# A hybrid encoder layer: states and rotation in front of attention, scans between its steps, q projections between the SSM output tiles

**Profiler page.** One profiled execution on the slowest core, in us unless ns is written; L12 is line 12 of the kernel. 1 busy time (PEld: TensorE's weight loads), 2 busy tenths in 40 slices (PEclk: granted clock), 3 DMA queues, 4 the chain that ended last, 5 costly groups with the idle time before them and its releaser, 6 DMA issues. The chain is left out here.

```text
span 1061.6 us, 20298 instructions; the slowest of 8 cores (1050.0 to 1061.6 us)
## 1 busy us (share of the span) xinstructions
PE 873.0 (82%) x7400; PEld 488.9 (46%) x7400; DVE 541.9 (51%) x967; ACT 370.5 (35%) x590; POOL 351.9 (33%) x303
## 2 busy tenths in 40 slices
PE   1557786588788777565869999999999999999997
PEld 1234443334434435433436665445556445666543
DVE  7989795455856837637312232542223363223255
ACT  5556336344456457244241231211122112113120
POOL 2589121380272361451400023431005142002243
PEclk9968897678779889787879999999999999999999
DMA  9773707921804404107569994219865315866021
GB/s 239 170 169 84 139 21 156 183 43 79 200 21 147 113 26 144 63 26 228 154 139 238 236 201 81 80 59 205 156 101 92 72 74 140 157 101 100 6 75 80
DMA packets 52592, 127.30 MB, mean 120 GB/s; under 512 B 9360, under 2 KB 25488, under 8 KB 52496
## 3 DMA queue, kind: packets, MB, share of 16 engines
q0 software_dynamic: 16592, 45.91, 27.7%
q1 hardware_dynamic: 35904, 80.09, 22.8%
HBM read 143.10 MB, written 30.10 MB: 163 GB/s over the span
## 5 line engine op out<-in xcount | busy, mean ns | idle before, releaser
L1914 PE MATMUL BIG<-d_hT,d_wgu 128*128 128x256 bf16 (+1 forms) x1376 | 233.0, 328 | 6.7 <-DVE d_actT L2017 6.7
L1914 PEld LDWEIGHTS BIG<-d_hT,d_wgu 128*128 128x128 bf16 x1376 | 135.4, 98 | 97.3 <-issue 8.0
L1926 PE MATMUL d_down<-d_wdn,d_actT 128*128 128x512 bf16 x792 | 171.4, 379 | 0.0
L2017 DVE TENSOR_TENSOR d_actT<-BIG,d_sgq 128x512 bf16<-128x512 f32 (+1 forms) x88 | 49.0, 558 | 169.7 <-PE BIG L1914 157.4
L1926 PEld LDWEIGHTS d_down<-d_wdn,d_actT 128*128 128x128 bf16 x792 | 77.5, 98 | 92.8
L1914 PE MATMUL ACC<-d_hT,d_wgu 128*128 128x256 bf16 (+1 forms) x688 | 118.0, 325 | 0.5 <-DVE d_actT L2017 0.5
L2042 POOL DMA_DIRECT2D d_wgu<-w_gate_up x62 | 33.0, 533 | 255.7 <-PE BIG L1914 167.3
L1945 ACT ACTIVATE d_sgq<-BIG 128x512 bf16<-128x512 f32 (+1 forms) x88 | 43.0, 490 | 169.1 <-PE BIG L1914 161.5
L580 PE MATMUL ACC<-tT,w_inb 128*128 128x512 bf16 (+1 forms) x288 | 80.2, 437 | 22.1 <-ACT tT L960 8.0
L1914 PEld LDWEIGHTS ACC<-d_hT,d_wgu 128*128 128x128 bf16 x688 | 67.2, 98 | 44.8 <-issue 1.0
L562 PE MATMUL TP<-identb,xb 128*128 128x128 bf16 x416 | 39.8, 258 | 57.3 <-ACT xb L931 38.4
(11 more groups left out here) (208 smaller groups left out, 1306.9 us busy)
## 6 DMA issues: line engine op xcount, KB each, us to landing
d_wgu<-w_gate_up POOLq DMA_DIRECT2D x66, 512.0 KB, 7.1
z_sc<-xr SPq DMA_DIRECT2D x18, 512.0 KB, 4.7
d_r1q<-z_sc SPq DMA_DIRECT2D x18, 512.0 KB, 12.5
xt<-xprev SPq DMA_DIRECT2D x16, 512.0 KB, 9.2
xt<-xmain SPq DMA_DIRECT2D x16, 512.0 KB, 7.0
xr<-xmain SPq DMA_DIRECT2D x16, 512.0 KB, 11.6
y_main<-d_yo SPq DMA_DIRECT2D x16, 512.0 KB, 2.6
wdn_bf<-w_down POOLq DMA_DIRECT2D x11, 512.0 KB, 11.5
```

The lines of the kernel that those rows point to most:

```text
L1914: ins = pe.matmul(gu_bank(u, g)[:, 0:cn], lhsT=wgu[b][:, kt, g * 128:(g + 1) * 128], rhs=hT[p % 2][:, kt, c0:c0 + cn], start=kt == 0, stop ...
L1926: ins = pe.matmul(dnb[h][:], lhsT=actT[:, j, n * 128:(n + 1) * 128], rhs=wdn[:, j, h * 512:(h + 1) * 512], start=j == 0, stop=j == NJ - 1)
L2017: dv.tensor_tensor(out=actT[:, j, c0:c0 + cn], in0=gu_bank(u, 1)[:, 0:cn], in1=sgq[u % 2][:, 0:cn], op=ALU.mult).then_inc(am, 1)
```

**Old kernel.**

| | before |
|---|---|
| time, median of 3 runs | 1057.66 us (1056.21 to 1058.02) |
| profiled execution: time | 1063.18 us |
| its span, slowest core (4) | 1061.6 us |
| spans of the 8 cores | 1050.0 to 1061.6 us |
| busy: TensorE, VectorE | 873.0 us (82%), 541.9 us (51%) |
| busy: ScalarE, GpSimd | 370.5 us (35%), 351.9 us (33%) |
| TensorE busy / granted clock, 300 to 350 us | 43.8 of 50 us / 0.89 |
| the same, 350 to 400 | 36.1 / 0.83 |
| 400 to 450 | 31.8 / 0.86 |
| 450 to 500 | 30.8 / 0.84 |
| 500 to 550 | 30.8 / 0.72 |
| 550 to 600 | 50.0 / 1.00 |

**Reference program.**

```python
proj = x @ w_in                                   # x: LayerNorm_in of the input, width 1024
q, k, v, u = jnp.split(proj, [512, 640, 768], -1) # 8 q heads, 2 kv heads of 64; u is 512 wide
a = window_attention(q, k, v)                     # chunks of 64, own chunk + 2 before, with sinks
# SSM: 32 groups, each one complex diagonal state of 64
h_t = a_bar * h_{t-1} + B_bar u_t                 # associative scan over positions
y = Re(C h) + d_skip * u
y = gelu(y);  s = y * sigmoid(y @ w_glu + b_glu)
h = LN1(alpha * x + concat(a, s) @ w_out)
g, up = jnp.split(h @ w_gate_up, 2, -1)           # 2816 each
y = LN2(alpha * h + (silu(g) * up) @ w_down)
```

**Change tried.**

- TensorE does `states` and the first mix tile ahead of a strip's first scores, and each attention step then has the mix tile after its own (the last step has none).
- VectorE does `rotate` ahead of attention, its sums behind the first z1, a scan half in steps 0 and 2 and a turn half in steps 1 and 3. The layer norm statistics of z1 move to steps 0 and 2. For strip 8 the rotation is ahead, the scan behind attention.
- After attention the u projections of the next strip come first, then each tile of `ssm_out` is followed by one q projection, and k and v stand beside `glu`. The GELUs stand each behind the copy of one q projection.
- The turned h no longer has a tile of its own (`hTb`): it is written into `tT`, which also holds the turned x, so the writes of x wait for the store of h.
- GpSimd does the residual of two tiles, the roots of the input norm, the residual of the other two, and then the casting loads; the loads of the first feed-forward weights wait for the last projection by its new place.

```diff
+    ACC_SEQ += [(("mix", _s - 1, 0, h), "dve") for h in range(2)]
     for _m in range(4):
-        if _s > 4:
-            ACC_SEQ += [(("mix", _s - 1, _m, h), "dve") for h in range(2)]
+        if _m < 3:
+            ACC_SEQ += [(("mix", _s - 1, _m + 1, h), "dve") for h in range(2)]
         if _m < TILES[_s]:
             ACC_SEQ += [(("pv", _s, _m, kv), "dve") for kv in range(2)]
     if _s + 1 < NSTRIP:
+        ACC_SEQ += [(("proj", _s + 1, n), "act") for n in U_GROUPS]
+    for _c in range(4):
+        ACC_SEQ += [(("ssm", _s, _c), "dve")]
+        if _s + 1 < NSTRIP:
+            ACC_SEQ += [(("proj", _s + 1, 4 + _c), "act")]
+    if _s + 1 < NSTRIP:
         ACC_SEQ += [(k, "act") for k in kvo_first(_s + 1)]
-        ACC_SEQ += [(("proj", _s + 1, n), "act") for n in Q_GROUPS + KV_GROUPS]
-        ACC_SEQ += [(k, "act") for k in kvo_last(_s + 1)]
-        ACC_SEQ += [(("proj", _s + 1, 0), "act")]
-    ACC_SEQ += [(("ssm", _s, c), "dve") for c in range(4)]
     for _h in range(2):
         if _s + 1 < NSTRIP:
-            ACC_SEQ += [(("proj", _s + 1, U_GROUPS[1 + _h]), "act")]
+            ACC_SEQ += [(("proj", _s + 1, n), "act") for n in BESIDE_GLU[_h]]
         ACC_SEQ += [(("glu", _s, c), "act") for c in (2 * _h, 2 * _h + 1)]
     if _s + 1 < NSTRIP:
-        ACC_SEQ += [(("proj", _s + 1, U_GROUPS[3]), "act")]
+        ACC_SEQ += [(("proj", _s + 1, n), "act") for n in BESIDE_GLU[2]]
+        ACC_SEQ += [(k, "act") for k in kvo_last(_s + 1)]
...
-        hTb = sb("hTb", [128, KT, 512], BF16)
-        sb("MG_rest", [128, 576], F32)
+        hold = sb("MG_rest", [128, 2624], F32)
...
-                        sp.wait_ge(s_mm, s - NPREV + 1)
...
-                            pe.wait_ge(at_ex, 2 * (row0(s) + TILES[s]))
+                            pe.wait_ge(at_ex, 2 * row0(s))
...
-                        pe.wait_ge(s_fr, max(1, s - NPREV))
+                        pe.wait_ge(s_fr, s - NPREV + 1)
...
                     if s == NPREV:
                         proj(s + 1, FILL[0])
+                    else:
+                        states(s)
+                        mix(s - 1, 0)
                     scores(s, 0, 0)
                     scores(s, 0, 1)
                     for m in range(4):
-                        if s > NPREV:
-                            mix(s - 1, m)
-                        elif m > 0:
+                        if s > NPREV and m < 3:
+                            mix(s - 1, m + 1)
+                        elif s == NPREV and m > 0:
                             proj(s + 1, FILL[m])
...
-                        transposes("x", s + 1, (1, 2))
+                        transposes("x", s + 1, (1, 2, 3))
+                        attn_tr(s, 3)
...
-                ssm_out(NPREV)
-                proj(5, (4, 5))
+                for ct in range(4):
+                    ssm_out(NPREV, (ct,))
+                    proj(5, (4 + ct,))
                 glu(NPREV, 0)
-                proj(5, (6,))
                 glu(NPREV, 1)
-                proj(5, (7,))
                 for s in range(NPREV + 1, NSTRIP):
                     attention(s)
-                    states(s, (0,))
                     if s + 1 < NSTRIP:
-                        transposes("x", s + 1, (3,))
-                    states(s, (1, 2, 3))
-                    if s + 1 < NSTRIP:
-                        attn_tr(s, 3)
-                        kv_out(s + 1, kvo_first(s + 1))
-                        proj(s + 1, Q_GROUPS + KV_GROUPS)
-                        kv_out(s + 1, kvo_last(s + 1))
-                        proj(s + 1, U_GROUPS[:1])
+                        proj(s + 1, U_GROUPS)
                     else:
                         transposes("h", s - 1)
-                    ssm_out(s)
+                    for ct in range(4):
+                        ssm_out(s, (ct,))
+                        if s + 1 < NSTRIP:
+                            proj(s + 1, (4 + ct,))
+                    if s + 1 < NSTRIP:
+                        kv_out(s + 1, kvo_first(s + 1))
                     for half in range(2):
                         if s + 1 < NSTRIP:
-                            proj(s + 1, U_GROUPS[1 + half:2 + half])
+                            proj(s + 1, BESIDE_GLU[half])
                         else:
                             ffn_early(0, half)
                         glu(s, half)
                     if s + 1 < NSTRIP:
-                        proj(s + 1, U_GROUPS[3:])
+                        proj(s + 1, BESIDE_GLU[2])
+                        kv_out(s + 1, kvo_last(s + 1))
...
-                    gi, dst = (0, tT) if kind == "x" else (2, h_turned(s))
+                    gi = 0 if kind == "x" else 2
+                    dst = tT
                     if kind == "x":
                         if s == 0:
                             act.wait_ge(p_cn, 16)
                         if s > 0:
-                            wait_acc_written(act, ("proj", s - 1, {4: 9, 5: 7}.get(s - 1, 5 if s == NPREV else 3)))
+                            wait_acc_written(act, last_proj(s - 1))
+                        if s > NPREV + 2:
+                            act.wait_ge(hT_o, 16 * (s - NPREV - 2))
                     elif s < SAMP - 1:
-                        act.wait_ge(y_g, 4 * (s + 2 - NPREV))
-                    elif s == SAMP - 1:
-                        wait_acc_written(act, ("proj", SAMP, 3))
+                        wait_acc_written(act, last_proj(s + 2))
...
-                        ev_kvo(kvo_first(s + 1))
-                        ev_proj(s + 1, 4)
                         ln1(s - 1, (0, 1))
-                        ev_proj(s + 1, 5)
-                        ev_proj(s + 1, 6)
+                        ev_proj(s + 1, 0)
+                        ev_proj(s + 1, 1)
                         ln1(s - 1, (2, 3))
-                        for n in (7, 8, 9):
-                            ev_proj(s + 1, n)
-                        ev_kvo(kvo_last(s + 1))
-                        ev_proj(s + 1, 0)
+                        ev_proj(s + 1, 2)
+                        ev_proj(s + 1, 3)
                     else:
                         ln1(s - 1, range(4))
                         ev_tT("h", s - 1)
-                    gelus(s)
+                    for ct in range(4):
+                        if s + 1 < NSTRIP:
+                            ev_proj(s + 1, 4 + ct)
+                        gelus(s, (ct,))
+                    if s + 1 < NSTRIP:
+                        ev_kvo(kvo_first(s + 1))
                     for half in range(2):
                         if s + 1 < NSTRIP:
-                            ev_proj(s + 1, 1 + half)
+                            for n in BESIDE_GLU[half]:
+                                ev_proj(s + 1, n)
                         sigmoids(s, half)
                     if s + 1 < NSTRIP:
-                        ev_proj(s + 1, 3)
+                        for n in BESIDE_GLU[2]:
+                            ev_proj(s + 1, n)
+                        ev_kvo(kvo_last(s + 1))
...
                 def rotate(s):
 
                     own.settle()
-                    if s > NPREV + 1:
-                        dv.wait_ge(hT_o, 16 * (s - NPREV - 1))
+                    if s > NPREV:
+                        dv.wait_ge(cat_d, 4 * (s - NPREV))
                     for comp in range(2):
                         own.did(dv.tensor_copy(out=mslot(M, comp)[:, :, 0], in_=Hc[:, comp]))
                     dv.wait_ge(s_mm, s - NPREV + 1)
                                 ins.then_inc(s_fr, 1)
                             else:
                                 own.did(ins)
+
+                def rotate_sums(s):
+
                     own.settle()
                     dv.wait_ge(s_fr, s - NPREV + 1)
                     for comp, op in ((0, ALU.add), (1, ALU.subtract)):
...
                 for s in range(NPREV + 1, NSTRIP):
+                    if s < SAMP:
+                        rotate(s)
+                    else:
+                        states_samp()
+                    z1(s - 1, 0)
+                    if s < SAMP:
+                        rotate_sums(s)
                     for m in range(4):
-                        if s > NPREV:
-                            z1(s - 1, m)
+                        if m < 3:
+                            z1(s - 1, m + 1)
                         if m < TILES[s]:
                             norm(s, m)
-                        if s > NPREV and m % 2 == 1:
-                            ln1_stats(s - 1, m - 1)
-                    if s > NPREV:
-                        ln1_means(s - 1)
+                        if m % 2 == 0:
+                            ln1_stats(s - 1, m)
+                        if m == 3:
+                            ln1_means(s - 1)
+                        if s < SAMP:
+                            if m % 2 == 0:
+                                scan_half(m // 2)
+                            else:
+                                turn_half(s, m // 2)
                     if s < SAMP:
```

(73 more changed lines are left out.)

**Predicted.** Feed-forward TensorE, untouched and at full width, sets the end; only its start can move. From 1057.7 us, 28.3 us removed and 4, 12 and 2 us added gave 1047.4 us, predicted as 1047, range 1037 to 1060.

**Outcome.** Slower: a run takes 2.3% more time than it did.

| | before | after |
|---|---|---|
| time | 1056.9 us (median of 4 runs) | 1.0227 of before (95%: 1.0185 to 1.0269), about 1081 us |
| profiled execution: time | 1063.18 us | 1076.61 us |
| spans of the 8 cores | 1050.0 to 1061.6 us | 1064.5 to 1074.8 us |
| busy, slowest core (4 before, 7 after): TensorE, VectorE | 873.0, 541.9 us | 864.9, 538.8 us |
| the same: ScalarE, GpSimd | 370.5, 351.9 us | 371.4, 356.8 us |

The change makes the kernel slower by about 2.3%. Runs in which one die had a much lower clock are left out of the ratio. No engine has much more work: the largest rise in busy time is GpSimd's, 4.9 us, and each engine has as many instructions as before. In core 7, from the first matmul behind the front part on, both kernels take the same: 538.0 us to the span of 1055.2 us before, 558.3 to 1074.8 us after. So all of the 20 us by which core 7 is longer is lost in the front.

What follows compares the result with a forecast made beforehand.

Steps and rivals of the forecast that it cites:

- its new order only moves work with slack: GpSimd's changed order of residuals, roots and loads was taken to cost nothing; no us were counted for it.
- The strongest other side that was named: VectorE paces all twelve attention steps through two ACC banks, 2.5 us each (30 us), h store 4 us; about 1064; slower 0.17.
- TensorE's 9.0 us under "issue": At the state matmuls behind attention, taken for a wait on the states' semaphore; nearly all of 9.0 us should go.
- 28.3 us removed: TensorE's waits behind attention: 5.1 us for states, 14.2 us for an SSM bank's reading, 9.0 us under "issue"; nearly all gone.
- 18 us added: New costs: 4 us for scores waiting on the rotation, 12 us in attention steps, 2 us for the store of h.
- 14.2 + 5.1: TensorE's waits behind attention, 14.2 us for an SSM bank's reading and 5.1 us for the states, nearly all to go.
- Scores waited for the rotation: Ahead of attention: rotation passes of 4.9 us behind a 3.9 us mix tile, about 1 us in each of four strips, 4 us.
- The waits for VectorE inside attention: Strips 5 to 7: statistics and scans in steps 0 and 2 outlast the mix, 15 us at most, 12 us counted.
- The forecast's 2 us for ScalarE waiting for the store of h: Turned h and turned x share a tile, so ScalarE may wait for the store in two strips; 2 us counted.

**Why the prediction was wrong.**

The forecast was 1047 us, range 1037 to 1060, faster; measured was about 1081 us, slower. The change was meant to free TensorE of its waits for VectorE's block of scans behind attention, and it did. Three things stood against it, and the largest was not in the sum.

1. **Main cause, missing from the sum: SyncE's order.** The step that failed is the one that put the rest at nothing: the argument followed TensorE and VectorE, said of GpSimd that its new order only moves work with slack, and had no term for SyncE. It never asked what the moved projections release. The first k/v copy of the sample rows moved from the head of strip 7's projections to behind its last q projection. SyncE's queue does its entries in order, and the store that waits for this copy stands ahead of the residual loads and the stacking of strip 8's u. SyncE was held 31.5 us in core 7, where it had been 5.6; GpSimd's residual started 14 us later than before, TensorE waited 8.4 us for u and 5.9 us (2.2 before) for the exponentials behind GpSimd's memsets, and strip 8 reached its second scores at 475.1 us instead of 461.4. With the store of these rows alone put behind the loads, the kernel took 1.0069 of before instead of 1.0227: about 16.7 of the 24 us. The strongest other side that was named, VectorE pacing all twelve attention steps for 30 us and a time of 1064 us, was not the main cause: those waits grew by 10.6 us (point 3).

2. **A wait misread: "issue" in the SSM output.** The forecast took TensorE's 9.0 us under "issue" for a wait for the same semaphore as the states, and counted it as removed. The traces show it to be the supply of TensorE's instructions. In strip 8 the stalls come in the middle of matmuls that need nothing, 128 matmuls apart in every core, with a weight load each. In the whole execution the instruction queue q8 moved 62 packets, 1.02 MB, which is about 16 KB each, and in core 7 three of them in the 30 us in which strip 8's three stalls end. The Trainium skill, "Advanced Engine Details and Errata", section "ISA Cache", says "Cache line size: 16KB → 256 instructions"; the 256 instructions between two stalls agree with it. In strips 5 to 7 these waits fell by 2.9 us and did not go (core 1: 8.3 + 1.9 us before, 7.3 after). In strip 8 they grew from 3.8 to 11.3 us, mean of the cores. A likely cause, read from the two traces and tried by no run alone, is that the scans are now done when TensorE gets there. The 3.8 us wait for Hb, in which a block could arrive, is gone, and TensorE runs through the small matmuls into the next missing block while 1.5 MB of h loads, 1 MB of stored h and two weight loads fill the DMA engines.

   That the stalls hang on this traffic was tried. With the h loads alone issued earlier they fell to a mean of 7.6 us and the kernel took 1.0173 of before, 5.7 us less, with intervals that overlap; with the cache rows' store behind the loads as well, it took 1.0004 against 1.0069 without the early h loads. With the DMA engines also kept free of the weight loads and the h store the stalls fell to 3.2 us and the time to 0.9980 of before. The kernel before issues its h loads as late, and it was not run with them early, so how much of these gains was a cost of the change is open.

3. **The gain of strips 5 to 7 was eaten.** The sum had 28.3 us removed, of which 4.1 us is an "issue" wait of strip 8, and 18 us added, so some 6 us gained by the end of strip 7. There the eight cores are level in the mean (448.4 us before, 448.3 after), and core 7 is 1.2 us ahead. By term, in core 1 from 225 to 450 us: TensorE's waits for the bank's reading and for Hb went from 13.1 + 6.5 to 0.4 us, 19.2 us gained, as forecast for them (14.2 + 5.1). "Issue" gave 2.9 us, where nearly all of it was to go. Scores waited for the rotation 7.5 us, in three waits, where 4 us were forecast: in strip 7 of core 7 the mix tile began at 380.2 us and took 3.6 us, and the scores could begin at 385.9, 2.1 us later than it ended. The waits for VectorE inside attention rose from 12.5 to 23.1 us (8.1 + 4.4 before; 10.0 + 8.2 + 3.1 + 1.8 after), by 10.6 us, where 12 us were forecast; this term was about right. Waits for ScalarE only changed places (GELU 2.9, turned x 3.4 and u 1.8 us came, waits for the turned attention values and for q went) and are 13.0 us before, 13.3 after. These terms leave a gain of 4 us in core 1, and it ends strip 7 1.0 us ahead; the other 3 us are not traced.

That the steps of attention pay for the scans is shown by putting the scans back behind attention, with the cache rows' store behind the loads and all else as changed: 1.0004 of before, against 1.0069 with the scans inside. In core 1 they cost TensorE 18.5 us of waits inside, 13.8 us behind. The scans behind attention and the early h loads were not tried together. With the cache rows' store behind, the h loads early and the scans inside, the kernel is level with before (1.0004, 0.9972 to 1.0036).

The forecast's 2 us for ScalarE waiting for the store of h did not come: there is no such wait in core 7's trace. GpSimd's lateness in strip 8 is put down to its loads, for which it waited 32.3 us; whether its new order costs anything by itself was not tried.

**What to carry to other kernels.**

When an operation moves in one engine's order, list who waits for its result in each in-order queue, and what stands behind that wait: here four stores of 32 KB, which nothing waits for, held the next loads for 31.5 us. A wait under "issue" in a dense row of small matmuls is to be checked for a fixed count of instructions between stalls, and for the DMA share at that time, before it is put down to a semaphore. And an engine that works behind a stretch and one that works inside it cost different waits: count both places from the rows, as with the scans (18.5 us inside, 13.8 us behind).

**What the runs showed of the hardware.**

- In strip 8's SSM output the two stalls of TensorE, with 128 matmuls from one to the other, ended 5.5 to 8.2 us apart by core in the changed kernel, in which core 7 had 7.4 us (512.6 and 520.0 us) at a DMA share of 0.74 to 1.01. With the h loads away they were 3.8 to 5.8 us apart, and with the weight loads and the h store away too still 3.3 to 3.8 us, in core 6 3.6 us (489.6 and 493.2 us) at a share of 0.03 to 0.19. The 256 instructions of one block took TensorE 1.4 us (512.6 to 514.0 us in core 7 of the changed kernel). So a dense row of these matmuls outruns its supply even on quiet DMA engines; what sets the remaining 3.3 to 3.8 us is open.
- Where TensorE's wait for Hb in strip 8 went away (3.8 us), its stalls in the same matmuls and the few behind them were longer: mean 3.8 us before, 11.3 us after. How much of that is the missing wait and how much the fuller DMA engines is open.
- Cores of one run start the second part up to 12 us apart (532.8 to 544.6 us before), so two kernels are better compared core by core and in the mean of the cores, by milestones, than by the page of the slowest core.
